# A two-block transformer kernel on one core: first strip cut into single row tiles, copies and a division of the first mixer in another order, the second mixer's gated unit ahead of its attention output strips

## The chip, the cores and the metric

One core of a Trainium2 chip runs the whole program once. The metric is the device time of that execution in microseconds (us). TensorE does the matrix products and the transposes (a transpose is a product with the identity), ScalarE (ACT) and VectorE (DVE) do what stands between them, GpSimd (POOL) some elementwise work and some loads, SyncE's queue (SP) the weight loads.

## The reference

The input x is 256 rows of 1024. The first block has two layers, each a gated feed-forward (2816 wide), a mixer, a cross attention to 256 memory rows and a second feed-forward. The second block mixes three branches behind three sigmoid gates, then has a feed-forward of 4096. What matters here, cut:

```python
x = x + 0.5 * swiglu(rms_norm(x, g[0]), ffn1_w_in[layer], ffn1_w_out[layer])
# first mixer (even): forgetting attention (eA, 8 heads) and differential attention (eB, 4 heads)
p = (p[:, :, 0] - lam * p[:, :, 1])            # eB: difference of two softmaxes, then rms norm of its output
mixed = concatenate([a_out, b_out]) @ w_out
# second block (one layer)
ya = swa_attention(...) @ w_o_swa              # branch 0
z = gelu(s5_ssm(u, ...)) @ w_glu
yb = (z[:, :512] * sigmoid(z[:, 512:])) @ w_o_ssm   # branch 1, behind the gated unit (glu)
yc = moba_attention(...) @ w_o_moba            # branch 2
mixed = sigmoid(g0) * ya + sigmoid(g1) * yb + sigmoid(g2) * yc
x = x + mixed @ w_out
```

## The kernel before

All products are in float32 and are made of three products of halves: each operand is split into a high part (fp32r) and the rest, and TensorE forms high x high, high x low and low x high (lines 424 to 426). The 256 rows are two row groups of 128 (t = 0, 1); the 1024 columns of an operand are eight tiles kt of 128.

**Weights.** They come in pieces, listed in order in `K.plan`. A full piece is 128 x 1024 elements, 512 KB. SP loads piece j into one of five raw buffers once the low half of piece j-5 is made (`sp_program`). ACT makes its high half (L1019) once TensorE is through with piece j-3, since there are three split buffers; DVE makes the low half (L1551). In each engine's program a call `weights(...)` stands two pieces ahead of the piece that TensorE is at. `Gemm.per` is how many row tiles kt of 512 columns a piece holds, two for a 512-column strip. A strip is a product with 512 output columns; strips alternate between pairs of PSUM banks, and a bank is opened again only when the engine that empties it has done so.

**Each engine's program is written out by hand**, in its own order, with semaphores between them. Work beside a strip stands "at piece p" of it.

**First feed-forward (f0).** At the start TensorE turns x (`norm_turns`, L489), ACT writes the turned high halves (`turned_halves`, L1052), DVE the low ones (`turned_lows`, L1624). Groups g = 0, 1 hold kt 0 to 3, groups 2 and 3 kt 4 to 7; groups 2 and 3 are turned after piece 0. The scale of each row comes from `x_squares` (ACT, L1040) and `row_rstd` (DVE, L1596 to L1611), then Silu (ACT, L1145) and the product (DVE, L1799), which TensorE turns (`turn`, L583) after the first piece of the next strip.

**First mixer (`even`).** The strips are bq, bk, bv, aq, ak, av, kv01, kv02, then the output projection; the attention items stand between their pieces. For the differential part: `diff_scores` (DVE), `diff_exps` (ACT), `blend` (DVE, L2046 to L2052), `prob_turn` (PE, L531), `probs` (ACT copy of the turned probabilities, L1112), `diff_weigh` (PE, L731), `diff_square` (ACT), `diff_sums` and `diff_weighed` (DVE, the division and the norm). For the other part: `score_a`, `item`, `item_exps`, `turn_a`, `probs`, `weigh_a` (PE, L559).

**Second mixer (`second`).** 40 steps s (list `MIXED`) carry the strips of keys, queries, gates and swa, with attention items at `SCORED_AT` and the state space at `DRIVEN_AT`. `keys_piece` makes, for each kt, one product for the keys in one bank and two for the values in a second bank. After step 39 TensorE runs moba0, glu1, glu0, moba1, ssm0, ssm1 and the projection so0, so1 with the turns of the mixed rows (L517) between them. The gated unit needs zin (Gelu of the state output, ACT L1468, high halves L1471, low halves DVE L2402), ssm0 and ssm1 need the unit's output, the turns need `gated_last` (DVE, L2316 and L2321), which needs POOL's sum of the other two branches (L2608).

Of the kernel before, what the change touches and what calls it, by code (L numbers as in the profile page):

```python
# [315 lines left out]
SWA_OUT, MOBA_OUT = 22, 34  # L316
LAM_INIT = 0.8 - 0.6 * math.exp(-0.3 * 0)


def gemms(K):  # L320

    S, G = K.S, {}
# [23 lines left out]
    for c in range(2):  # L346
# [6 lines left out]
        add(f"glu{c}", wide(hT), 4, ("w_glu_2", 0), 512 * c, lambda kt: S.alo.at(("o", "zin", kt)), True)  # L353
# [4 lines left out]
    for f in FFNS:  # L358
        for c in range(f.nch):
            cols = ((256 * c, 256), (f.F + 256 * c, 256)) if f.gated else ((512 * c, 512),)  # L360
            G[f"{f.name}up{c}"] = Gemm(f"{f.name}up{c}", both(hT), 8, (f.w_in, f.l), cols, normed(f.name))
    return G
# [29 lines left out]
def pe_program(K, G, A):  # L392
# [472 lines left out]
    def second():  # L865
# [11 lines left out]
        def keys_piece(name, n):  # L877
# [6 lines left out]
            for kk in range(4):  # L884
# [3 lines left out]
                if kt == 7:  # L888
                    ins.then_inc(*S.dense.done((name, 0)))
                open_bank(pair[1])  # L890
# [83 lines left out]
        gemm("moba0", *gated(2)[0])  # L974
        gemm("glu1", S.silu.at(("glu", 0)), S.silu.at(("glu", 1)))
        gemm("glu0", S.product.at(("glu", 0)), S.product.at(("glu", 1)))
        gemm("moba1", *gated(2)[1])
# [4 lines left out]
        gemm("ssm1", *gated(1)[1], None, {0: lambda: out_of(0, 0), 1: lambda: out_of(0, 1)})  # L982
        project_x("s", "so", "f4", (0, 1, 2, 3), {0: lambda: out_of(1, 0), 1: lambda: out_of(1, 1)})
# [19 lines left out]
def act_program(K, G, A):  # L1003
# [113 lines left out]
    def ffn(f, beside={}, extra={}, following=None, gain=0):  # L1117
# [10 lines left out]
        for c in range(f.nch):  # L1128
            for p in pieces(f"{f.name}up{c}"):
                if p == 1 and c:  # L1130
                    high(c - 1)
                if p == 1 and c == 0:
                    turned_halves(f.name, f.g0, K.hT, (2, 3))
                    x_squares(f.name, f.before, (1,))
# [55 lines left out]
    def even():  # L1190
# [63 lines left out]
        for p in pieces("av"):  # L1254
# [153 lines left out]
    def second():  # L1408
# [24 lines left out]
        def sigmoids(branch):  # L1433
            for c in range(2 * branch, 2 * branch + 2):
                for t in range(2):
                    gsl = K.gates[branch][:, t, 512 * (c % 2):512 * (c % 2) + 512]
                    act.wait_ge(*S.gate.at((c, t)))
                    E.activation(gsl, gsl, ACT.Sigmoid).then_inc(*S.gate.done((c, t, "open")))
        for s, (name, n) in enumerate(MIXED):
# [18 lines left out]
            if s in SCORED_AT:  # L1458
                i = SCORED_AT[s]
                item_exps("mA" if i >= 6 else "sA", i % 6)  # L1460
            if s == STRIP_END["gate2"]:
                sigmoids(0)
            if s == STRIP_END["gate3"]:
                sigmoids(2)
        zin = K.uT
        for J in range(4):
            act.wait_ge(*S.scan.at(("z", J)))
            E.activation(zin[:, J, :], zin[:, J, :], ACT.Gelu_apprx_tanh).then_inc(*S.act_own.done(("gelu", J)))  # L1468
        for J in range(4):
            act.wait_ge(*S.act_own.at(("gelu", J)))  # L1470
            E.activation(K.hT[0][:, J, :], zin[:, J, :], ACT.Copy).then_inc(*S.ahi.done(("o", "zin", J)))  # L1471
        strip("moba0")
# [6 lines left out]
        for m in range(2):  # L1479
            act.wait_ge(*S.product.at(("glu", m)))  # L1480
            E.activation(flat(K.hT, 4 + 2 * m, 2)[0], K.qT[:, 4 + 2 * m:6 + 2 * m, :].rearrange("p a b -> p (a b)"),
                         ACT.Copy).then_inc(*S.ahi.done(("o", "ys", m)))
        strip("moba1")
        strip("ssm0")
        for p in pieces("ssm1"):
            if p == 1:
                out_halves("s0", 0, (0,))
        project_x("s", "so", "f4", 88, (0, 1, 2, 3), {0: lambda: out_halves("s0", 0, (1,)), 1: lambda: out_halves("s1", 4, (0,)),
                                                      2: lambda: out_halves("s1", 4, (1,))})
# [25 lines left out]
    ffn(FFNS[0], {(2, 1): step_sizes, (3, 0): angles}, {  # L1515
# [21 lines left out]
def dve_program(K, G, A):  # L1537
# [238 lines left out]
    def ffn(f, beside={}, extra={}, following=None, gain=0, after=None):  # L1776
# [8 lines left out]
        for c in range(f.nch):  # L1785
            for p in pieces(f"{f.name}up{c}"):
                if p == 1 and c:
                    low(c - 1)
                if p == 1 and c == 0:
                    turned_lows(f.name, f.g0, K.hT, (2, 3))  # L1790
                if p == 2 and c == 0:
# [173 lines left out]
    def even():  # L1965
# [733 lines left out]
```

## Time and profile before

| | |
|---|---|
| median of 3 runs | 1695.1 us (1692.23 to 1695.7) |
| profiled execution, its own time | 1693.98 us |
| its span in the trace | 1692.7 us |
| TensorE busy | 1659.9 us (98%) |
| VectorE busy | 1101.6 us (65%) |
| ScalarE busy | 862.8 us (51%) |
| GpSimd busy | 237.2 us (14%) |
| mean granted TensorE clock | 0.995 of full |

Times in the trace are from the span's start. A line such as L1019 is a line of the kernel; where a helper is shared, many places have one line. In brackets stands how long the engine had been idle and what ended it. Matmuls overlap, so the spacing of their starts, and not their duration, is what one costs.

### The profile page before, as it was taken

How to read it: one execution, taken by the hardware profiler on the slowest of the kernel's cores; microseconds unless marked ns; L12 is line 12 of the kernel's file. 1: busy time of each engine (PE TensorE's matmuls, PEld its weight loads, DVE VectorE, ACT ScalarE, POOL GpSimd, SP SyncE). 2: the span in 40 equal slices, each digit the busy share in tenths (PEclk: the TensorE clock that was granted, in tenths of full speed). 3: DMA queues.
4: the chain of work that ended last, by engine and by line, in shares of the span. 5: the costliest groups of instructions: out<-in, count | busy, mean ns of one | idle time of the engine just before them, and what ended most of it. 6: DMA issues, size and time to landing. Idle time of an engine off the chain costs nothing.

```text
span 1692.7 us, 21342 instructions
## 1 busy us (share of the span) xinstructions
PE 1659.9 (98%) x8136; PEld 1377.7 (81%) x8136; DVE 1101.6 (65%) x1743; ACT 862.8 (51%) x1320; POOL 237.2 (14%) x343
## 2 busy tenths in 40 slices
PE   8999999999999999999999999999999999999997
PEld 6888887788888888888889888888898778788886
DVE  5766788757556556555776685655568887765555
ACT  5555557655555445444554455544444445554443
POOL 2499701000000000000000000000044442100000
PEclk9999999899999999999999999999999999999999
DMA  9566665434465555555654443555574444555552
GB/s 277 184 212 203 221 164 173 137 124 137 140 196 187 177 187 184 186 187 187 200 160 149 160 153 118 186 188 190 187 232 138 131 125 137 174 177 192 184 182 99
DMA packets 185216, 293.05 MB, mean 173 GB/s; under 512 B 13495, under 2 KB 106202, under 8 KB 184218
## 3 DMA queue, kind: packets, MB, share of 16 engines
q1 hardware_dynamic: 180256, 274.81, 50.8%
q0 software_dynamic: 4368, 16.29, 3.1%
q8 instruction: 64, 1.05, 0.2%
q10 hardware_dynamic: 490, 0.59, 0.1%
q14 instruction: 38, 0.31, 0.1%
HBM read 286.12 MB, written 5.25 MB: 172 GB/s over the span
## 4 chain that ended last, share of the span: by engine, by line
PE 91%; DVE 4%; ACT 3%; issue 1%; DMA 0%; SPq 0%; ACTq 0%; DVEq 0%
PE b L424 27%; PE b L426 26%; PE b L425 26%; DVE wlo L1551 2%; ACT whi L1019 2%; PE b L583 2%; PE b L546 1%; PE b L559 1%; PE b L929 1%; PE b L489 1%; PE b L792 1%; PE b L941 1%; PE b L808 1%; PE b L531 1%; PE b L505 1%
## 5 line engine op out<-in xcount | busy, mean ns | idle before, releaser
L1551 DVE TENSOR_TENSOR wlo<-raw,whi 128x1024 fp32r<-128x1024 f32 x522 | 653.5, 1254 | 482.9 <-ACT whi L1019 482.1
L1019 ACT ACTIVATE whi<-raw 128x1024 fp32r<-128x1024 f32 x522 | 549.9, 1055 | 586.9 <-PE b L426 584.9
L424 PE MATMUL b<-whi,hT 128*128 128x512 f32 (+1 forms) x1184 | 469.7, 397 | 5.0 <-DVE wlo L1551 3.5
L426 PE MATMUL b<-whi,hT 128*128 128x512 f32 (+1 forms) x1184 | 460.0, 388 | 0.0
L425 PE MATMUL b<-wlo,hT 128*128 128x512 f32 (+1 forms) x1184 | 459.1, 388 | 0.0
L424 PEld LDWEIGHTS b<-whi,hT 128*128 128x128 f32 x1184 | 223.3, 189 | 58.0 <-issue 9.7
L424 PE MATMUL b<-whi,oT 128*128 128x512 f32 x672 | 265.1, 394 | 0.5 <-ACT R L1478 0.3
L426 PE MATMUL b<-whi,oT 128*128 128x512 f32 x672 | 262.0, 390 | 0.0
L425 PE MATMUL b<-wlo,oT 128*128 128x512 f32 x672 | 261.7, 389 | 0.0
L426 PEld LDWEIGHTS b<-whi,hT 128*128 128x128 f32 x1184 | 223.2, 188 | 46.8
L425 PEld LDWEIGHTS b<-wlo,hT 128*128 128x128 f32 x1184 | 223.7, 189 | 42.5 <-issue 0.5
L426 PEld LDWEIGHTS b<-whi,oT 128*128 128x128 f32 x672 | 126.2, 188 | 26.6
L424 PEld LDWEIGHTS b<-whi,oT 128*128 128x128 f32 x672 | 126.3, 188 | 26.2 <-issue 0.9
L425 PEld LDWEIGHTS b<-wlo,oT 128*128 128x128 f32 x672 | 126.3, 188 | 25.4
L1099 ACT ACTIVATE R<-R,st 128x256 f32<-128x256 f32 (+1 forms) x96 | 43.5, 455 | 76.9 <-DVE st L1724 30.4
L424 PE MATMUL b<-hT,whi 128*128 128x256 f32 (+1 forms) x248 | 72.6, 293 | 0.7 <-DVE wlo L1551 0.7
L2591 POOL DMA_DIRECT2D biasB<-in_rel x1 | 0.9, 915 | 507.5 <-PE b L583 507.5
L425 PE MATMUL b<-hT,whi 128*128 128x256 f32 (+1 forms) x248 | 70.1, 283 | 0.0
L426 PE MATMUL b<-hT,wlo 128*128 128x256 f32 (+1 forms) x248 | 70.0, 282 | 0.0
L1145 ACT ACTIVATE biasA<-b,st 128x256 f32<-128x256 f32 x88 | 41.1, 474 | 44.1 <-PE b L426 42.8
L1632 DVE TENSOR_TENSOR oT<-b,oT 128x512 fp32r<-128x512 f32 x80 | 53.5, 683 | 10.0 <-ACT oT L1058 5.0
L2544 POOL DMA_DIRECT2D biasA<-in_alibi x1 | 0.5, 540 | 410.0 <-DVE biasB L1799 410.0
(308 smaller groups left out, 1755.7 us busy)
## 6 DMA issues: line engine op xcount, KB each, us to landing
raw<-in_ffn_w_in SPq DMA_DIRECT2D x352, 256.0 KB, 3.0
raw<-in_ffn_w_out SPq DMA_DIRECT2D x88, 512.0 KB, 3.3
raw<-in_w_ff SPq DMA_DIRECT2D x64, 512.0 KB, 3.4
raw<-in_w_in SPq DMA_DIRECT2D x40, 512.0 KB, 3.6
raw<-in_x_w_kv SPq DMA_DIRECT2D x32, 512.0 KB, 3.5
raw<-in_even_w_in SPq DMA_DIRECT2D x24, 512.0 KB, 4.2
raw<-in_odd_w_in SPq DMA_DIRECT2D x24, 512.0 KB, 3.8
raw<-in_x_w_q SPq DMA_DIRECT2D x16, 512.0 KB, 3.9
```

The source lines that it names most:

```text
L424: T.matmul(out, ah, bh, start=start, stop=False, skip_group_check=skip)
L425: T.matmul(out, ah, bl, start=False, stop=False, skip_group_check=skip)
L426: return T.matmul(out, al, bh, start=False, stop=stop, skip_group_check=skip)
L489: ins = T.transpose(banks[b][:, (2 * i + t) * P:(2 * i + t + 1) * P], src[:, t, kt * P:(kt + 1) * P], ident)
L505: ins = T.transpose(banks[b][:, i * P:(i + 1) * P], K.sqj[t][:, i * P:(i + 1) * P], ident)
L531: ins = T.transpose(banks[b][:, k * P:(k + 1) * P], src[:, k * P:(k + 1) * P], ident)
L583: ins = T.transpose(banks[b][:, (2 * i + t) * P:(2 * i + t + 1) * P], K.fa[(2 * c + t) % 4][:, col:col + P], ident)
L1019: E.activation(K.whi[j % NSPLIT][:, 0:n], K.raw[j % NRAW][:, 0:n], ACT.Copy).then_inc(*S.whi.done(j))
L1099: ins = E.activation(s3[:, h, :], s3[:, h, :], ACT.Exp, bias=nm[:, h:h + 1], accum_out=sm[h])
L1145: ins = E.activation(s[:, 0:256], bank[:, 0:256], ACT.Silu, scale=rs)
L1551: V.tensor_tensor(K.wlo[j % NSPLIT][:, 0:n], K.raw[j % NRAW][:, 0:n], K.whi[j % NSPLIT][:, 0:n].bitcast(F32), ALU.subtract).then_inc(*S.wl ...
L1632: V.tensor_tensor(lo, src, hi.bitcast(F32), ALU.subtract).then_inc(*S.alo.done(key))
```

## The change

1. f0's first strip has pieces of one row tile: eight of 128 x 512 instead of four of 128 x 1024. The high and low halves of group 0 come ahead of the weights' halves, those of group 1 behind piece 0's. Groups 2 and 3, the squares and `row_rstd` move to other pieces of the strip, and the load of the masks goes behind piece 6.
2. First mixer: the copies `probs("eB", 1)` and `probs("eA", 1)` on ACT move one piece earlier, ahead of `diff_exps(2)` and `item_exps("eA", 2)`; `diff_sums(1)` goes beside `diff_sums(0)` and `diff_weighed` one piece earlier on DVE.
3. `keys_piece` makes all four key products of a piece, then all value products.
4. Second mixer: Gelu and the halves of zin go into steps 30 (J = 0 to 2) and 37 (J = 3), into the tiles of mT. After step 39 the order is glu1, glu0, moba0, ssm0, moba1, ssm1; the two turns of the first half of the mixed rows stand in moba1 and ssm1, those of the second after the second and third piece of the projection. A one-element Sigmoid stands before the unit's Sigmoid.

```diff
+ZIN_AT = {30: (0, 1, 2), 37: (3,)}
-        add(f"glu{c}", wide(hT), 4, ("w_glu_2", 0), 512 * c, lambda kt: S.alo.at(("o", "zin", kt)), True)
+        add(f"glu{c}", wide(mT), 4, ("w_glu_2", 0), 512 * c, lambda kt: S.alo.at(("o", "zin", kt)), True)
+    G["f0up0"].per, G["f0up0"].n = 1, 8
...
@@ keys_piece (PE)
                 if kt == 7:
                     ins.then_inc(*S.dense.done((name, 0)))
+            for kk in range(4):
+                kt = 4 * n + kk
                 open_bank(pair[1])
...
@@ second (PE)
-        gemm("moba0", *gated(2)[0])
         gemm("glu1", S.silu.at(("glu", 0)), S.silu.at(("glu", 1)))
         gemm("glu0", S.product.at(("glu", 0)), S.product.at(("glu", 1)))
-        gemm("moba1", *gated(2)[1])
+        gemm("moba0", *gated(2)[0])
         gemm("ssm0", *gated(1)[0])
-        gemm("ssm1", *gated(1)[1], None, {0: lambda: out_of(0, 0), 1: lambda: out_of(0, 1)})
-        project_x("s", "so", "f4", (0, 1, 2, 3), {0: lambda: out_of(1, 0), 1: lambda: out_of(1, 1)})
+        gemm("moba1", *gated(2)[1], None, {1: lambda: out_of(0, 0)})
+        gemm("ssm1", *gated(1)[1], None, {0: lambda: out_of(0, 1)})
+        project_x("s", "so", "f4", (0, 1, 2, 3), {1: lambda: out_of(1, 0), 2: lambda: out_of(1, 1)})
...
@@ ffn (ACT)
-                if p == 1 and c == 0:
+                if c == 0 and p == (1 if f.before else 2):
                     turned_halves(f.name, f.g0, K.hT, (2, 3))
+                if c == 0 and p == (1 if f.before else 4):
                     x_squares(f.name, f.before, (1,))
@@ even (ACT)
             elif p == 1:
                 diff_square(0, 0)
+                probs("eB", 1)
                 diff_exps(2)
             elif p == 2:
-                probs("eB", 1)
                 query_sums(0)
...
             if p == 0:
                 head_squares("kv01", None, "ak")
+                probs("eA", 1)
                 item_exps("eA", 2)
             elif p == 1:
-                probs("eA", 1)
                 item_exps("eA", 3)
@@ second (ACT)
+            if s in ZIN_AT:
+                for J in ZIN_AT[s]:
+                    act.wait_ge(*S.scan.at(("z", J)))
+                    E.activation(zin[:, J, :], zin[:, J, :], ACT.Gelu_apprx_tanh).then_inc(*S.act_own.done(("gelu", J)))
...
+        E.activation(K.stat("warm", 2)[:, 1:2], K.stat("warm", 2)[:, 0:1], ACT.Sigmoid).then_inc(*S.act_own.done())
@@ start (ACT)
+    act.wait_ge(*S.copied_d.at("gains"))
+    turned_halves("f0", 0, K.hT, (0,))
     weights(0)
-    act.wait_ge(*S.copied_d.at("gains"))
-    turned_halves("f0", 0, K.hT, (0, 1))
-    x_squares("f0", None, (0,))
+    turned_halves("f0", 0, K.hT, (1,))
+    weights(1)
@@ ffn (DVE)
-                if p == 2 and c == 0:
+                if c == 0 and p == (2 if f.before else 6):
                     row_rstd(f.name)
@@ even (DVE)
                 item(0)
                 diff_sums(0)
+                diff_sums(1)
             elif p == 2:
                 item(1)
-            elif p == 3:
-                diff_sums(1)
                 diff_weighed()
@@ sp_program
-        elif j == 1:
+        elif j == 6:
             Q.dma_start(K.cst[:, P:CONST_N], D["consts"][:, P:CONST_N]).then_inc(*S.masks.done(0, step=16))
```

## Rows read from the trace of the kernel before

**Rows 1.** The page: busy time, the chain that ended last, one costly group.

```profile
PE 1659.9 (98%) x8136; PEld 1377.7 (81%) x8136; DVE 1101.6 (65%) x1743; ACT 862.8 (51%) x1320; POOL 237.2 (14%) x343
...
PE 91%; DVE 4%; ACT 3%; issue 1%; DMA 0%; SPq 0%; ACTq 0%; DVEq 0%
...
L1019 ACT ACTIVATE whi<-raw 128x1024 fp32r<-128x1024 f32 x522 | 549.9, 1055 | 586.9 <-PE b L426 584.9
```

**Rows 2.** Waits of TensorE, whole span: us in total, times, longest us.

```profile
PE b L424 <- DVE wlo L1551: 4.1, 3, 3.1
...
PE b L731 <- ACT R L1112: 3.4, 1, 3.4
PE b L559 <- ACT R L1112: 2.7, 1, 2.7
PE b L517 <- DVE M L2321: 1.5, 2, 0.9
PE b L424 <- DVE vsb L2295: 0.8, 1, 0.8
...
PE b L424 <- ACT R L1478: 0.3, 1, 0.3
```

**Rows 3.** Windows: length, busy PE PEld DVE ACT POOL, granted clock, DMA share, GB/s.

```profile
296.00:301.00 5.00, 5.00 (x20) 4.11 (x20) 4.34 (x8) 2.97 (x8) 0.00 (x0) 0.66 0.33 108
327.00:340.00 13.00, 10.43 (x42) 8.12 (x43) 11.12 (x28) 7.90 (x19) 0.00 (x0) 0.74 0.33 118
1395.00:1412.00 17.00, 17.00 (x85) 13.28 (x84) 12.70 (x19) 9.07 (x14) 7.12 (x7) 1.00 0.36 110
```

**Rows 4.** Timeline of the first strip: start us, duration us, what.

```profile
8.15 1.55 ACT L1052 ACTIVATE hT<-b,gcol 128x256 fp32r<-128x256 f32 x4
...
9.42 1.65 DVE L1624 SCALAR_TENSOR_TENSOR hT<-b,gcol,hT 128x256 fp32r<-128x256 f32 x4
...
10.39 0.77 PE L424 MATMUL b<-whi,hT 128*128 128x512 f32 x1 [3.09 <-DVE wlo L1551]
...
11.81 0.63 PE L424 MATMUL b<-whi,hT 128*128 128x512 f32 x1
...
20.60 0.39 PE L424 MATMUL b<-whi,hT 128*128 128x512 f32 x1
...
21.28 0.39 PE L424 MATMUL b<-whi,hT 128*128 128x512 f32 x1
```

**Rows 5.** Timeline around the first strip's end: scale, halves, product, turn.

```profile
21.04 0.15 DVE L1596 TENSOR_TENSOR st<-st 128x2 f32<-128x2 f32 x1
...
23.73 1.22 DVE L1551 TENSOR_TENSOR wlo<-raw,whi 128x1024 fp32r<-128x1024 f32 x1
...
25.63 0.88 DVE L1799 SCALAR_TENSOR_TENSOR biasB<-b,st,biasA 128x256 f32<-128x256 f32 x2 [0.68 <-ACT biasA L1145]
...
26.73 0.60 PE L583 MATMUL b<-cst,biasB 128*128 128x128 f32 x4
```

**Rows 6.** Timeline of the first mixer, strips av to kv02, three engines.

```profile
295.82 1.13 PE L731 MATMUL b<-M,R 128*128 128x128 f32 x8 [3.37 <-ACT R L1112]
...
297.20 0.88 DVE L2052 SCALAR_TENSOR_TENSOR R<-R,st 128x256 f32<-128x256 f32 x2
298.00 1.28 DVE L1670 TENSOR_TENSOR sqj<-b,st 128x512 f32<-128x512 f32 x2
...
302.36 0.48 PE L424 MATMUL b<-whi,mT 128*128 128x512 f32 x1
...
327.00 0.51 ACT L1099 ACTIVATE R<-R,st 128x256 f32<-128x256 f32 x1 [6.73 <-DVE st L2021]
```

**Rows 7.** Second mixer: turned rows on TensorE; ScalarE's table switch in gate2's step.

```profile
1478.21 0.79 PE L517 MATMUL b<-cst,M 128*128 128x128 f32 x4 [0.56 <-DVE M L2321]
...
1408.11 1.28 ACT L1429 ACT_TABLE_LOAD   x1
1409.57 1.37 ACT L1429 ACTIVATE biasB<-b,st 128x512 f32<-128x512 f32 x2 [0.18 <-PE b L426]
```

More of the change, by code:

```diff
@@ L1438, in sigmoids @@
                     E.activation(gsl, gsl, ACT.Sigmoid).then_inc(*S.gate.done((c, t, "open")))
+        zin = K.uT
         for s, (name, n) in enumerate(MIXED):
@@ L1460, in second @@
                 item_exps("mA" if i >= 6 else "sA", i % 6)
+            if s in ZIN_AT:
+                for J in ZIN_AT[s]:
+                    act.wait_ge(*S.scan.at(("z", J)))
+                    E.activation(zin[:, J, :], zin[:, J, :], ACT.Gelu_apprx_tanh).then_inc(*S.act_own.done(("gelu", J)))
+                for J in ZIN_AT[s]:
+                    act.wait_ge(*S.act_own.at(("gelu", J)))
+                    E.activation(K.mT[0][:, J, :], zin[:, J, :], ACT.Copy).then_inc(*S.ahi.done(("o", "zin", J)))
             if s == STRIP_END["gate2"]:
@@ L1464, in second @@
                 sigmoids(2)
[L1465 to L1472, printed above, removed]
+        E.activation(K.stat("warm", 2)[:, 1:2], K.stat("warm", 2)[:, 0:1], ACT.Sigmoid).then_inc(*S.act_own.done())
         strip("glu1")
@@ L1482, in second @@
                          ACT.Copy).then_inc(*S.ahi.done(("o", "ys", m)))
+        strip("moba0")
+        strip("ssm0")
         strip("moba1")
-        strip("ssm0")
         for p in pieces("ssm1"):
[L1486 to L1489, printed above, removed]
+            out_halves("s0", 0, (p,))
+        project_x("s", "so", "f4", 88, (0, 1, 2, 3), {2: lambda: out_halves("s1", 4, (0,)), 3: lambda: out_halves("s1", 4, (1,))})
     def row_loads():
@@ L1510, in act_program @@
     E.activation(K.stat("warm", 2)[:, 1:2], K.stat("warm", 2)[:, 0:1], ACT.Copy).then_inc(*S.act_own.done())
+    act.wait_ge(*S.copied_d.at("gains"))
+    turned_halves("f0", 0, K.hT, (0,))
     weights(0)
-    act.wait_ge(*S.copied_d.at("gains"))
-    turned_halves("f0", 0, K.hT, (0, 1))
-    x_squares("f0", None, (0,))
-    ffn(FFNS[0], {(2, 1): step_sizes, (3, 0): angles}, {
+    turned_halves("f0", 0, K.hT, (1,))
+    weights(1)
+    ffn(FFNS[0], {(0, 1): lambda: x_squares("f0", None, (0,)), (2, 1): step_sizes, (3, 0): angles}, {
         4: lambda: mem_squares(0), 6: lambda: second_row("m0", K.M), 7: mem_halves(0, (0, 1)), 8: mem_halves(0, (2, 3))})
@@ L1788, in ffn @@
                     low(c - 1)
-                if p == 1 and c == 0:
+                if c == 0 and p == (1 if f.before else 2):
                     turned_lows(f.name, f.g0, K.hT, (2, 3))
-                if p == 2 and c == 0:
+                if c == 0 and p == (2 if f.before else 6):
                     row_rstd(f.name)
@@ L2397, in second @@
             weights(K.at[name, n] + AHEAD)
+            for J in ZIN_AT.get(s - 1, ()):
+                dve.wait_ge(*S.ahi.at(("o", "zin", J)))
+                V.tensor_tensor(K.mT[1][:, J, :], zin[:, J, :], K.mT[0][:, J, :].bitcast(F32), ALU.subtract).then_inc(*S.alo.done(("o", "zin", J)))
         gated(0, 1, "swa")
-        strip("moba0")
-        for J in range(4):
-            dve.wait_ge(*S.ahi.at(("o", "zin", J)))
-            V.tensor_tensor(K.hT[1][:, J, :], zin[:, J, :], K.hT[0][:, J, :].bitcast(F32), ALU.subtract).then_inc(*S.alo.done(("o", "zin", J)))
-        gated(2, 0, "moba")
         strip("glu1")
@@ L2413, in second, with last_gates @@
             low_halves(K.hT, 4 + 2 * m, pair_of(K.qT, 4 + 2 * m), ("o", "ys", m))
-        strip("moba1")
-        gated(2, 1, "moba")
+        strip("moba0")
+        gated(2, 0, "moba")
         strip("ssm0")
+        for p in pieces("moba1"):
+            gated_last(0, p)
         for p in pieces("ssm1"):
             if p == 0:
-                gated_last(0, 0)
-                gated_last(0, 1)
-            else:
-                out_lows("s0", 0, (0,))
-        def second_piece():
+                gated(2, 1, "moba")
+            out_lows("s0", 0, (p,))
+        def last_gates():
             gated_last(1, 0)
-            out_lows("s0", 0, (1,))
             gated_last(1, 1)
-        project_x("s", "so", "f4", 88, (0, 1, 2, 3), {0: second_piece, 1: lambda: out_lows("s1", 4, (0,)), 2: lambda: out_lows("s1", 4, (1,))})
+        project_x("s", "so", "f4", 88, (0, 1, 2, 3), {0: last_gates, 2: lambda: out_lows("s1", 4, (0,)), 3: lambda: out_lows("s1", 4, (1,))})
     def end_gained(t, n):
@@ L2444, in dve_program @@
     preamble()
+    turned_lows("f0", 0, K.hT, (0,))
     weights(0)
@@ L2448, in mem_lows @@
         return lambda: turned_lows(f"m{l}", (5 * l + 3) * 8, K.mT, groups)
-    turned_lows("f0", 0, K.hT, (0, 1))
+    turned_lows("f0", 0, K.hT, (1,))
     ffn(FFNS[0], {(2, 2): trig_turns, (2, 3): trig_angles, (3, 1): trig_tables, (3, 2): trig_factors, (3, 3): input_matrices},
```

## The prediction, made blind

> **What bounds the kernel now.** I read the page first: TensorE is busy for 98% of the span and makes 91% of the chain that ended last, so whatever the other engines do beside it is free until TensorE waits for it [rows 1]. All of the change can gain is in TensorE's waits and in the time at which its clock was not fully granted. So the waits of TensorE came second [rows 2], and windows of granted clock third, since a wait can cost more than its length [rows 3]. Then I followed each wait in the timelines [rows 4 to 7]. The waits that the change touches are one of 3.1 at the first product, 3.4 and 2.7 in the first mixer (both for an ACT copy, L1112), 0.8 ahead of the first key product, and in the second mixer 1.5 (two, L517), 0.3 (L1478) and about 0.7 of the L1551 line. After the two long ones the clock fell: 0.66 granted over 5 us and 0.74 over 13 us, which is (1 - 0.66) x 5 = 1.7 us and (1 - 0.74) x 13 = 3.4 us lost [rows 3], levels 1.2 and 2.4 GHz mixed. So the mixer's two waits really cost 3.4 + 1.7 + 2.7 + 3.4 = 11.2 us, and the change stands or falls there.
>
> **First strip.** Now the first product starts at 10.39, held by the low halves of hT, which stand behind a full piece's high half on ACT and low half on DVE [rows 4]. Afterwards, with the gains copied, group 0's high halves start at about 6.8 (an estimate: 1.3 before the 8.15 of now, as the 1.06 of L1019 goes behind them) and take half of 1.55; its low halves half of 1.65; the low half of a half piece half of 1.22. That is 6.8 + 0.8 + 0.85 + 0.65 = 9.1 to 9.2: the first product comes 1.2 us earlier. But what is late next? A new piece is half as long, yet the three split buffers are as many, so ACT may make the high half of the next strip's first piece (the ninth) only when the sixth is done. Products cost 1.42 for the first three, slow (10.39 to 11.81), and 0.227 each later (20.60 to 21.28 is three) [rows 4]. Six slow products, eight transposes at about 0.15 and 30 products: 9.2 + 2.8 + 1.2 + 6.8 = 20.0. Then high half 1.05 [rows 1], low half 1.2, `row_rstd` 2.7 (21.04 to 23.73), one more low half 1.2, two products 0.9 [rows 5]: 27.0. TensorE wants to turn these products; it did so at 26.73 before, without a wait. So the 1.2 us turn into a wait of some 1.5 us at L583, and the strip is worth **+0.3**. Bounds: -1.2 if that chain is shorter than I make it; +2.0 if the clock falls in the new wait (1.7 was lost after the 3.4 wait, [rows 3]). The loads: 16 issues instead of 8, the masks' load behind twelve more of them, and five raw buffers half full. TensorE uses half a piece in 12 / 2 x 0.227 = 1.4 us, and the ninth piece's load is issued after the fourth low half, some 6 us ahead of its use; I cost that at nothing, and it stays in the upper bound.
>
> **First mixer, first wait.** `diff_weigh(1)` waits 3.37 until 295.82 for a copy that ACT does only behind `diff_exps(2)` and a weights' half [rows 6]. One piece earlier ACT is idle and the turned probabilities are there before TensorE finishes the piece, so the wait goes whole. What is late next is DVE: `blend(2)` ends at 297.20 + 0.88 = 298.1, and `head_scale` for ak at 298.00 + 1.28 = 299.3 [rows 6]. Neither is moved. TensorE would be through with its piece at 292.4 + 0.9 + 12 x 0.227 = 296.1, waits 2.0 us for the first, then for the second; four transposes of 0.45 after 299.3 the strip kv01 starts, at 299.75 instead of 302.36 [rows 6]: **-2.6**. Check: 3.4 + 1.7 - 2.4 of new waits = 2.7.
>
> **First mixer, second wait.** `weigh_a(1)` waits 2.7 for a copy that stood behind `item_exps("eA", 2)`; that one began at 327.00 after 6.73 us of idle ACT, for a maximum that DVE made late because the division and norm (`diff_weighed`) stood ahead of it [rows 6]. The copy now goes ahead of the exponentials and the division a piece earlier, beside a piece for which DVE has the low halves ready; I find DVE's item(2) some 5 us ahead of its need. ACT now stands waiting for TensorE's `turn_a(1)` with `item_exps(2)` queued behind it; these are needed one piece (2.8 us) and more after, and take 1.1. Wait and slow clock go: **-6.1**; at least 3 (only half goes), at most 6.6.
>
> **The clock after the 2.0 us gap.** No row shows a gap of 2.0 us. Below it is the gap of 0.9 in the second mixer (row of 1.5 in two), with no fall there; above it 2.7 with a fall. 2.0 is nearer to 2.7, and transposes around it keep TensorE short of work until 299.75, so I take one fall as after the first wait: **+1.7**; bounds 0 and 3.4.
>
> **Key products.** The wait of 0.8 is for the bank of the value products. Four key tiles of three products of 256 columns come ahead of it now, at about 0.12 each 1.4 us, more than the wait: **-0.9** (-0.5 to -1.0). The number of products is the same.
>
> **Second mixer.** Gelu and halves of zin leave the place ahead of the unit, so the 0.7 goes; the unit's Sigmoid finds its table loaded and has all of glu0 to be done in, so the 0.3 goes. moba0 (24 products at 0.227, 5.4 us) covers product and halves of the unit ahead of ssm0; moba1 covers `gated_last(0, ..)` and, before it, ssm0 covers POOL's sum. The turns get a piece more: M's first quarter is there some 1.7 us ahead of its turn. So the 1.5 of L517 goes, and with it the stretching of the turns themselves (four took 0.79 [rows 7] against 0.60 for four at L583 [rows 5]) and restarts, about 1.0 for all. Sum **-3.5**; at least 2.5 less one new wait of 0.5, at most 4.0. In steps 30 and 37 ACT gets three and one Gelu with their copies (about a third of a us each, 2.0 and 0.7) and a table load of 1.3 each; in steps 29 to 32 it is busy for 9.1 of 17 us [rows 3], and its high half there would end 0.3 later than now; DVE's three lows of 0.35 fall into idle time. I cost them at nothing. If the cover were gone, gate2's emptying would be 1 to 2 us late.
> A table switch costs 1.3 in this trace: the load starts at 1408.11 and takes 1.28, the next operation starts at 1409.57, and that only because it waited 0.18 for TensorE [rows 7].
> The Trainium skill ("ScalarE: Activation LUTs", section "What ACT_TABLE_LOAD costs") puts a switch to another set at about 2.66 us, load and drain; by it the estimate for this part would be -1.7 instead of -3.5. The trace does not agree for this kernel, so the sum goes by 1.3.
>
> **Sum.** +0.3 - 2.6 - 6.1 + 1.7 - 0.9 - 3.5 = -11.1. The profiled execution took 1693.98 (span 1692.7 and 1.3 around it), which gives 1682.9; the median of the runs is 1.1 above it, so I predict **1684.0**.
>
> **Rivals.**
> - *No fall of the clock in the mixer's gap*: -12.8, 1682.3. For it: the gap is shorter than both that were followed by one. 0.27.
> - *The first strip keeps its 1.2 us*: -12.6, 1682.5. For it: `row_rstd` is the only long link, and my links are rounded. 0.08.
> - *The first strip is starved or its wait slows the clock*: +2.0 there, -9.4, 1685.7. For it: the buffers hold less ahead than before; against it: 1.5 us is nearer to 0.9 than to 2.7. 0.12.
> - *The second wait goes only by half* (ACT held at the turn, DVE late with item 2): -8.0, 1687.1. 0.05.
> - *Switches dearer than here*: ScalarE would hold back gate2's emptying by 1.8 us, as it has two switches around three Gelus there: -9.3, 1685.8. This is the way the page's figure would turn it. The trace speaks against it. 0.03.
> - *Slower*: the slow clock does not end after 299.75. Between the pieces of kv01 and kv02 stand short products (L546, L559), and after the 2.7 wait the clock stayed low longer than after the 3.4 one [rows 3]. Eight pieces of 2.7 us at half rate instead of 1.7 us of loss: +22 - 1.7, total +9, 1704. It decides from 11.1 us more of loss, that is four pieces at half rate. Against it: kv01 ran at full clock from 302.36 on with the same mix. 0.03.
> - *No effect*: the waits come back elsewhere to the last us, as TensorE's other waits are set by DVE: within 0.2%. 0.03.
>
> **How the numbers follow.** The forecast case has 0.39. Within 0.2% (3.4 us) is about what a measurement of this kernel can tell from no change. Faster by more: all but the last two and some of the half-gone case, 0.92; same 0.04; slower 0.04. The range leaves out the last two and the extremes of terms at one time: low from -12.8 with the tail's 4.0 and the strip's -1.2 (about 1680), high from the half-gone wait with a second fall (about 1689).
>
> **What would show it.** Right: no wait of L731 and L559 for L1112; a wait of about 2 us of L531 for L2052 near 296; clock 1.00 where it was 0.74; kv01 starting some 2.6 us earlier and kv02 some 9 (7 with a fall); no wait of L517; first product near 9.2 and a wait of some 1.5 us of L583 for L1799 near 25. Wrong: clock below 1.00 through kv01 and kv02; waits of TensorE for L1019's pieces in the first 30 us; a wait of gate3's first products for ACT L1429.

## The result, and the profile after

The changed kernel takes **1688.85 us** (median of 5 runs, 1685.87 to 1690.48) against 1695.7 us before (5 runs, 1692.23 to 1695.94): a ratio of 0.9963 [0.9948, 0.9978]. It is faster by some 6 us; 11.1 had been forecast. The median is 4.9 us above the forecast of 1684.0, at the upper end of the range that the prediction works out (about 1680 to 1689). That it lies so near is luck: the upper end stood for a second wait that goes only by half, with a second fall of the clock, and neither came. The profiled execution is the slowest of the five runs (1690.48), so the marks below show rather more loss than a typical run has. Its span is 1688.7 us, 4.0 less than before, where the sum asked for 11.1.

First the page of the changed kernel, the lines that answer to [rows 1]. TensorE is as busy as before (98%), and both groups of halves have four members more.

```profile
PE 1659.2 (98%) x8136; PEld 1378.0 (82%) x8136; DVE 1103.4 (65%) x1747; ACT 865.0 (51%) x1326; POOL 236.6 (14%) x343
...
PE 93%; DVE 4%; ACT 2%; issue 1%; DMA 1%; ACTq 0%; SPq 0%; DVEq 0%
...
L1024 ACT ACTIVATE whi<-raw 128x1024 fp32r<-128x1024 f32 (+1 forms) x526 | 550.6, 1048 | 587.1 <-PE b L429 578.9
```

The waits of TensorE in the changed kernel, whole span (us in total, times, longest), beside [rows 2]. L427 to L429 are the products (L424 to L426 before), L586 the turn of an FFN's products (L583), L534 the turn of probabilities (L531), L1024 and L1558 the high and low halves of weights (L1019 and L1551).

```profile
PE b L492 <- DMA cst<-in_consts: 5.2, 1, 5.2
PE b L586 <- DVE biasB L1806: 3.7, 1, 3.7
PE b L427 <- DVE wlo L1558: 3.7, 3, 1.9
PE b L492 <- DVE x L1764: 3.4, 11, 0.4
PE b L534 <- DVE R L2059: 2.5, 2, 2.2
```

What was to go has gone: no wait for the copies of probabilities, none in the second mixer's tail, none for the bank of the value products. What was not on the list has come: 3.7 us at L586, in the first 32 us, and among the three waits for low halves a new one of 1.47 us. Waits for weight pieces in the first 30 us were one of the prediction's signs of being wrong.

Windows of the changed kernel (length; busy PE, PEld, DVE, ACT, POOL; granted clock; DMA share; GB/s), the mixer's beside [rows 3]:

```profile
20.00:25.00 5.00, 3.56 (x16) 2.63 (x14) 1.95 (x3) 1.70 (x3) 0.00 (x0) 1.00 1.09 201
25.00:30.00 5.00, 3.02 (x12) 2.18 (x12) 2.94 (x18) 1.65 (x2) 0.00 (x0) 1.00 1.07 374
30.00:35.00 5.00, 3.25 (x10) 2.56 (x11) 4.00 (x6) 3.91 (x6) 0.00 (x0) 0.61 0.91 320
35.00:40.00 5.00, 5.00 (x18) 3.98 (x17) 1.18 (x2) 1.06 (x1) 0.00 (x0) 0.71 0.64 205
305.00:310.00 5.00, 3.70 (x17) 3.05 (x18) 4.57 (x7) 5.00 (x10) 0.00 (x0) 0.76 0.37 125
325.00:340.00 15.00, 15.00 (x79) 11.69 (x79) 13.53 (x32) 8.03 (x17) 0.00 (x0) 1.00 0.34 108
```

In the kernel before, the four windows from 20 to 40 us show TensorE busy throughout at a clock of 1.00. Now it is busy for 14.8 of these 20 us, and the clock's fall costs 0.39 x 5 + 0.29 x 5 = 3.4 us more.

**Where the time went, by marks.** Taking the same instruction in both traces, the changed kernel's less the other's:

| stretch | mark | before | after | change | predicted |
|---|---|---|---|---|---|
| first strip | TensorE comes to the mixer's second weighing | 292.45 | 300.35 | +7.9 (+8.07 at the marks before it) | +0.3 |
| first mixer | a product behind kv02 | 340.05 | 341.14 | -7.0 | -7.0 |
| key products | from 1250.00 (1251.23 after) to | 1350.05 | 1350.05 | -1.2 | -0.9 |
| second mixer | a product behind it | 1559.91 | 1555.75 | -4.2 | -3.5 |

So one term carries the miss, with 7.8 us too much; the last two gave 1.0 us more than forecast. The timeline of the changed kernel at the end of its first strip (start, duration, what, idle before and its releaser), where [rows 5] had no wait at the turn:

```profile
22.65 1.06 ACT L1024 ACTIVATE whi<-raw 128x1024 fp32r<-128x1024 f32 x1 [1.85 <-DMA raw<-in_ffn_w_in]
...
25.02 0.50 PE L427 MATMUL b<-whi,hT 128*128 128x512 f32 x1 [1.47 <-DVE wlo L1558]
...
27.44 0.23 DVE L1618 SCALAR_TENSOR_TENSOR st<-st 128x1 f32<-128x1 f32 x2
...
28.33 1.06 ACT L1024 ACTIVATE whi<-raw 128x1024 fp32r<-128x1024 f32 x1 [4.62 <-DMA raw<-in_ffn_w_in]
29.41 1.28 ACT L1151 ACT_TABLE_LOAD   x1
...
30.70 0.84 ACT L1151 ACTIVATE biasA<-b,st 128x256 f32<-128x256 f32 x2
31.21 0.88 DVE L1806 SCALAR_TENSOR_TENSOR biasB<-b,st,biasA 128x256 f32<-128x256 f32 x2 [0.56 <-ACT biasA L1151]
...
31.75 1.29 PE L586 MATMUL b<-cst,biasB 128*128 128x128 f32 x4 [3.71 <-DVE biasB L1806]
...
32.69 0.78 PE L427 MATMUL b<-whi,hT 128*128 128x512 f32 x1
```

Read it from the bottom: the turn waits for the product, the product for the Silu, and the Silu had its factor (27.6) and its bank (28.0) but stood on ScalarE **behind** the high half of the tenth weight piece, which waited 4.62 us for a transfer. The profile names VectorE as the releaser of the turn; the cause is a load three steps back.

### The profile page after: what moved, and what is told of

Its sections match the earlier page's. It is cut to its first block, busy times and chain, and to the rows that moved or that the text cites. A ratio compares the mean times of both kernels' runs of the same rounds, so it can differ in the third digit from the quotient of the medians.

```text
span 1688.7 us, 21364 instructions
## 1 busy us (share of the span) xinstructions
PE 1659.2 (98%) x8136; PEld 1378.0 (82%) x8136; DVE 1103.4 (65%) x1747; ACT 865.0 (51%) x1326; POOL 236.6 (14%) x343
## 4 chain that ended last, share of the span: by engine, by line
PE 93%; DVE 4%; ACT 2%; issue 1%; DMA 1%; ACTq 0%; SPq 0%; DVEq 0%
PE b L427 27%; PE b L429 27%; PE b L428 27%; PE b L586 2%; PE b L549 2%; DVE wlo L1558 1%; PE b L562 1%; PE b L492 1%; PE b L934 1%; ACT whi L1024 1%; PE b L534 1%; PE b L795 1%; PE b L946 1%; PE b L811 1%; PE b L508 1%
## 5 line engine op out<-in xcount | busy, mean ns | idle before, releaser
L1558 DVE TENSOR_TENSOR wlo<-raw,whi 128x1024 fp32r<-128x1024 f32 (+1 forms) x526 | 654.3, 1247 | 479.6 <-ACT whi L1024 479.0
L1024 ACT ACTIVATE whi<-raw 128x1024 fp32r<-128x1024 f32 (+1 forms) x526 | 550.6, 1048 | 587.1 <-PE b L429 578.9
L427 PE MATMUL b<-whi,hT 128*128 128x512 f32 (+1 forms) x1184 | 470.6, 397 | 4.3 <-DVE wlo L1558 3.7
L429 PE MATMUL b<-whi,hT 128*128 128x512 f32 (+1 forms) x1184 | 459.9, 388 | 0.0
L427 PEld LDWEIGHTS b<-whi,hT 128*128 128x128 f32 x1184 | 223.6, 189 | 57.6 <-issue 9.9
L427 PE MATMUL b<-whi,oT 128*128 128x512 f32 x672 | 264.8, 394 | 0.0
L429 PE MATMUL b<-whi,oT 128*128 128x512 f32 x672 | 261.9, 390 | 0.0
L429 PEld LDWEIGHTS b<-whi,hT 128*128 128x128 f32 x1184 | 223.2, 189 | 46.9
L429 PEld LDWEIGHTS b<-whi,oT 128*128 128x128 f32 x672 | 126.1, 188 | 26.6
L427 PEld LDWEIGHTS b<-whi,oT 128*128 128x128 f32 x672 | 126.2, 188 | 25.4
L427 PE MATMUL b<-hT,whi 128*128 128x256 f32 (+1 forms) x216 | 62.8, 291 | 0.0
L428 PE MATMUL b<-hT,whi 128*128 128x256 f32 (+1 forms) x216 | 61.0, 282 | 0.0
L429 PE MATMUL b<-hT,wlo 128*128 128x256 f32 (+1 forms) x216 | 61.0, 282 | 0.0
```

The source lines that it names most:

```text
L427: T.matmul(out, ah, bh, start=start, stop=False, skip_group_check=skip)
L428: T.matmul(out, ah, bl, start=False, stop=False, skip_group_check=skip)
L429: return T.matmul(out, al, bh, start=False, stop=stop, skip_group_check=skip)
L1024: E.activation(K.whi[j % NSPLIT][:, 0:n], K.raw[j % NRAW][:, 0:n], ACT.Copy).then_inc(*S.whi.done(j))
L1558: V.tensor_tensor(K.wlo[j % NSPLIT][:, 0:n], K.raw[j % NRAW][:, 0:n], K.whi[j % NSPLIT][:, 0:n].bitcast(F32), ALU.subtract).then_inc(*S.wl ...
```

## The experiments

All were timed in 5 rounds (e8 has four runs, e11 eight), each ratio against runs of the kernel before from the same session, whose medians were 1694.88 to 1695.7. "Strip" is the change's first part, in which the first strip goes in eight pieces of one row tile.

| run | us (range) | ratio to before |
|---|---|---|
| changed kernel | 1688.85 (1685.87-1690.48) | 0.9963 [0.9948, 0.9978] |
| e1 strip undone | 1681.14 (1680.16-1683.38) | 0.9919 [0.9905, 0.9932] |
| e2 strip alone | 1701.53 (1696.53-1702.46) | 1.0032 [1.0020, 1.0045] |
| e3 masks early | 1684.40 (1683.47-1684.74) | 0.9935 [0.9923, 0.9948] |
| e4 ten half places | 1688.44 (1687.72-1689.25) | 0.9961 [0.9948, 0.9973] |
| e5 GpSimd's loads late | 1683.48 (1681.84-1685.23) | 0.9930 [0.9917, 0.9942] |
| e6 both e3 and e5 | 1683.92 (1682.93-1685.72) | 0.9933 [0.9921, 0.9946] |
| e7 only the first tile split | 1681.15 (1679.62-1682.46) | 0.9914 [0.9900, 0.9928] |
| e8 e1 and the blend earlier | 1681.06 (1680.26-1682.06) | 0.9916 [0.9902, 0.9929] |
| e9 e7 and an early Silu | 1681.81 (1681.34-1683.61) | 0.9925 [0.9913, 0.9938] |
| e10 e7, e8's blend, early Silu | 1682.88 (1681.47-1684.27) | 0.9929 [0.9916, 0.9941] |
| e11 second mixer alone | 1689.60 (1685.21-1692.10) | 0.9972 [0.9961, 0.9982] |
| e12 first mixer alone | 1687.17 (1685.53-1687.82) | 0.9952 [0.9940, 0.9965] |

### The strip taken out, and the strip alone

e1 is the changed kernel without this line and the edits that go with it on ScalarE, VectorE and SyncE; e2 is the kernel before with them.

```diff
-    G["f0up0"].per, G["f0up0"].n = 1, 8
```

> The changed kernel with only its first strip put back as it was before (four pieces of two row tiles, old order at the start, masks' load behind piece 1). Theory (the first strip loses 8 us, because the ninth and tenth weight pieces land late, and the other three edits gain 12.2): 1695.7 - 12.2 = 1683.5 us, span near 1680.5, no wait of more than 0.5 us between the first product and 200 us. Rival (the strip's loss is the price of cutting the start anywhere, and part of it is in the later edits' new positions): 1686 to 1689. The wait for blend(2) near 296 should still be about 2.0 to 2.2 us and be followed by a stretch at lower granted clock.

> The kernel before with only the first strip's part of the change. Theory: 8 us slower than before in a profile, so about 1703.5 us (1701 to 1705); waits of TensorE of about 1.5 us before the ninth piece and 3.7 us at the turned products, granted clock near 0.83 between 20 and 40 us. Rival (the loss needs the other edits): 1695 to 1697.

Both came out on the same side. Without the strip the rest gives 0.9919, so the strip costs about 7.5 us in the changed kernel (0.0044 of 1695) and 5 to 7 us by itself. By itself it is slower than no change. e1 came 2.4 us under the expected 1683.5. In its profile TensorE waits nowhere between the first product and 200 us, and not for the product (biasB) at the turn; the wait of 2.15 us for the blend and the lower clock behind it (0.67) are there as expected.

e2's time is as expected, but its waits are shared out in another way than in the changed kernel: 2.93 us ahead of the ninth piece and 1.39 at the turn, with a clock of 0.91 between 20 and 40 us, where 1.5, 3.7 and 0.83 had been expected. Its profile is of its fastest run (1696.53, the others 1700.88 to 1702.46).

### The masks' load

```diff
-        elif j == 6:
+        elif j == 1:
```

> The changed kernel with the masks' load (452 KB) put back behind piece 1 from behind piece 6. Theory A (five raw buffers that hold half pieces keep the loads from running ahead, and the DMA engines stand half idle from 11 to 17 us): the masks fill part of that idle time, pieces 8 and 9 land about 1 us earlier (452 KB at the 360 GB/s of the full stretches is 1.3 us), 1686 to 1688.5. Theory B (the masks' load in front of pieces 7 to 9 is the cause): the waits for pieces 8 and 9 go, and with them the slow clock: 1681 to 1683. Theory C (the number of issues on the queue is the cause): no change, 1688 to 1690, or a little slower.

The time fell by 4.5 us, some 60% of the strip's cost, to 1684.40. That lies between the values of theories A and B and bears out neither alone; C is out. The clock stays at 1.00 up to 300 us. ScalarE's wait for the tenth piece in e3's timeline, and the turn's in its waits, are about half of what they were:

```profile
24.29 1.06 ACT L1024 ACTIVATE whi<-raw 128x1024 fp32r<-128x1024 f32 x1 [1.95 <-DMA raw<-in_ffn_w_in]
```

```profile
PE b L586 <- DVE biasB L1806: 2.0, 1, 2.0
```

### Twice as many places for half pieces

The eight half pieces lie two to a buffer, so that as many bytes are in flight as before, with a semaphore for each of the ten places.

```diff
+def raw_of(j):
+    return (j // 2, 512 * (j % 2)) if j < 8 else ((j - 4) % NRAW, 0)
...
-            act.wait_ge(*S.loaded[j % NRAW].at(j))
+            act.wait_ge(*S.loaded[j % 10].at(j))
```

> The changed kernel, but the eight half pieces of the first strip use the two halves of the raw buffers as ten places, so that the loads may run as far ahead in bytes as before; number of issues, masks' load and all orders are as in the changed kernel. Theory A (depth of the ring in bytes): pieces 8 and 9 land in time, DMA rate between 11 and 17 us at 300 GB/s or more, the wait at the turned products is down from 3.7 to about 1.5 us, the clock stays up: 1681 to 1684. Theories B and C (masks' place, number of issues): no change, 1688 to 1690.

The time did not change (1688.44), so theory A is out. TensorE's wait ahead of the ninth piece fell to 0.20 us, but the tenth piece, issued earlier, at 13.6 and 14.6 us instead of 16.8 and 17.2, still arrived only for ScalarE at 27.73, after a wait of 4.79 us: its second load took 13.1 us to land. The ring holds fewer bytes in the changed kernel, but that is not by itself what costs.

### GpSimd's own loads

GpSimd issues 1.6 MB of loads of its own from the moment at which the second weight piece lands: two rows of 128 KB spread over the partitions, `b_re` and `b_im` in four pieces of 64 KB, and `mem` in two of 512 KB. Here they wait for the thirteenth piece.

```diff
-    pool.wait_ge(*S.loaded[1].at(1))
+    pool.wait_ge(*S.loaded[12 % NRAW].at(12))
     small_loads()
```

> The changed kernel with one wait moved: GpSimd's own loads (two small rows of 128 KB, the four 64 KB pieces of b_re and b_im, the 1 MB of mem) start when the thirteenth weight piece has landed (about 30 us) instead of the second (9.8 us). Theory C, these loads lie in the DMA queues together with the eighth to tenth pieces and are what makes them late (rates of 96 to 181 GB/s at 12 to 16 us and 20 to 24 us while the DMA engines were busy): the ninth and tenth pieces land without a wait of ScalarE over 1 us, the first strip ends by about 27 us and the time is 1682 to 1684.5. Theory M, only the masks' load behind the seventh piece makes them late: 1687.5 to 1689.5, with the wait of 4 to 5 us for the tenth piece still there.

> The changed kernel with both moved: the masks' load back behind the second piece, GpSimd's loads behind the thirteenth. If the two collisions are the whole loss of the strip in eight pieces, the strip keeps the 1.2 us of its earlier first product and the time is 1679.5 to 1680.5, below the 1681.1 of the changed kernel without its strip. If eight small pieces cost something by themselves (sixteen issues, half as much in flight in five places), it stays at 1682 to 1684.5. If GpSimd's loads don't matter, 1684 to 1685, as with the masks alone.

Theory C held: 1683.48, 5.4 us less, and ScalarE waits 0.6 us in all for weights instead of 7.4 (first 40 us). Theory M, the masks alone, is out. e5 moves all of GpSimd's loads at once, so which of them holds the weights back is not shown. The loads that SyncE issued between 12 and 22 us, one line of the DMA view from each kernel (count, KB each, median us from issue to landing): the changed kernel,

```profile
raw<-in_ffn_w_in SPq DMA_DIRECT2D x8, 256.0 KB, 9.9
```

e5, with GpSimd's loads out of the way,

```profile
raw<-in_ffn_w_in SPq DMA_DIRECT2D x8, 256.0 KB, 3.2
```

and the kernel before, in the same stretch:

```profile
raw<-in_ffn_w_in SPq DMA_DIRECT2D x4, 256.0 KB, 6.8
```

The tenth piece's two loads were issued at 16.8 to 17.8 us in the changed kernel and took 8.8 and 11.1 us:

```profile
raw<-in_ffn_w_in SPq DMA_DIRECT2D x1, 256.0 KB, 8.8
raw<-in_ffn_w_in SPq DMA_DIRECT2D x1, 256.0 KB, 11.1
```

Issued at 17.3 to 18.2 in e5 they took 2.8 and 3.0. The ninth piece's, issued at 14.2 and 14.8, took 6.3 and 7.9 in the changed kernel and, issued at 13.5 and 13.9, 3.2 and 3.5 in e5. The kernel before has long landings too: its second piece of the next strip took 8.1 and 9.0 us, but it was issued at 9.6 and 10.1. There the pieces that TensorE needs by 27 us had all been issued by 12 us, ahead of GpSimd's large loads (16.2 to 20.6). In the changed kernel the ninth piece is issued behind GpSimd's two rows of 128 KB (9.9 to 11.1 us), and the tenth among its large loads (15.4 to 19.8 us), behind `b_re`. The Trainium skill ("DMA: Bandwidth & Descriptors", section "Issuing engines are not separate DMA queues") says that transfers started by any engine run on the same 16 DMA engines and interleave; by that rule the weights should be slowed by GpSimd's loads though they have a queue of their own. The trace agrees, with 9.9 against 3.2 us.

e6 missed its lower value: moving the masks as well brought nothing more (1683.92). ScalarE has no wait for the ninth and tenth pieces' loads, and yet the turn waits. Its timeline, all engines:

```profile
20.81 1.06 ACT L1024 ACTIVATE whi<-raw 128x1024 fp32r<-128x1024 f32 x1 [0.41 <-PE b L429]
...
23.05 0.15 DVE L1603 TENSOR_TENSOR st<-st 128x2 f32<-128x2 f32 x1
...
25.84 1.28 ACT L1151 ACT_TABLE_LOAD   x1 [2.60 <-DVE st L1618]
...
27.13 0.84 ACT L1151 ACTIVATE biasA<-b,st 128x256 f32<-128x256 f32 x2
...
28.18 0.94 PE L586 MATMUL b<-cst,biasB 128*128 128x128 f32 x4 [1.97 <-DVE biasB L1806]
```

This is nearly the chain that the prediction had drawn (high half behind the sixth piece, low half, row factor, product), with TensorE through with its products at 26.2. Where the prediction put a further low half (1.2 us) ahead of the products, the trace has the table load (1.28 us) and the first Silu. The chain ends at 28.2 instead of 27.0, so the earlier first product turns into a wait at the turn, and more than that: e6 is 2.4 us slower than e1 by the ratios, whose intervals overlap. The profiles say the same. The mixer's first weighing starts at 285.77 in e6, at 291.66 in the changed kernel, and at 282.91 to 283.60 in four of the five profiles with the old strip (before, e8, e11, e12). So some 2.2 to 2.9 us of the strip's loss have nothing to do with loads. The fifth, e1, has 285.30: marks of single profiles scatter by some 2 us here.

### Only the first tile split

```diff
-    G["f0up0"].per, G["f0up0"].n = 1, 8
+    G["f0up0"].starts, G["f0up0"].n = (0, 1, 2, 4, 6, 8), 5
```

> The changed kernel with its first strip in five pieces: one row tile, one row tile, then three pieces of two; the masks' load behind the third piece, GpSimd's loads when the third has landed, the squares and the row factor as in the kernel before. If the loss comes from many small pieces in a ring of five places and from the late masks, this keeps the earlier first product (9.2 us against 10.4) and loses nothing: 1679.5 to 1680.5. If any split of the first pieces is given back in the loads behind them, 1681 to 1683.

The edits that go with this line: the masks' load stands behind the third piece, GpSimd's loads wait for the third instead of the second, and the squares and the row factor stand at other pieces. So the run tests these together.

1681.15, and e1 has 1681.14. ScalarE has no wait for a load behind 13.9 us, and TensorE's first wait for low halves is 2.1 us instead of 3.4; what it gives back is this line of e7's waits, which e1 does not have:

```profile
PE b L588 <- DVE biasB L1808: 1.4, 1, 1.4
```

The end of this strip is set by the row factor's chain, so the earlier start brought nothing.

### The table load taken out of the chain

In e9 ScalarE computes a Silu of one column behind the last squares, in e7's kernel. In e10 the next section's blend is added.

```diff
+                    if not f.before:
+                        E.activation(K.stat("warm", 2)[:, 1:2], K.stat("warm", 2)[:, 0:1], ACT.Silu).then_inc(*S.act_own.done())
```

> The first strip in five pieces (one, one, two, two, two row tiles) and one added operation: ScalarE computes a Silu of one column behind the last squares, so that the table is loaded (1.28 us) while ScalarE would wait for the row factor. The chain behind the first strip is row factor, table load, silu, product, turn; without the load in it the turn's wait of 1.4 us in the five-piece kernel goes: 1679.7 to 1680.2, against 1681.15. If the earlier load only delays ScalarE's high halves and the wait stays with them: 1681 to 1682.

The rival held: 1681.81. The load moved as meant, and the chain began later by as much:

```profile
19.67 1.28 ACT L1144 ACT_TABLE_LOAD   x1
20.96 0.20 ACT L1144 ACTIVATE st<-st 128x1 f32<-128x1 f32 x1
21.07 2.00 ACT L1026 ACTIVATE whi<-raw 128x1024 fp32r<-128x1024 f32 x2
...
23.29 0.15 DVE L1607 TENSOR_TENSOR st<-st 128x2 f32<-128x2 f32 x1
...
26.09 0.84 ACT L1155 ACTIVATE biasA<-b,st 128x256 f32<-128x256 f32 x2 [3.02 <-DVE st L1622]
```

In e7 the two high halves start at 19.69 and the row factor at 21.93; here at 21.07 and 23.29, both 1.4 us later. The 1.28 us left one place of the chain and came back in another, ahead of its first link.

The load and what follows it take 1.29 us (19.67 to 20.96), and 1.30 in the second mixer of the changed kernel (1402.55 to 1403.85). The Trainium skill ("ScalarE: Activation LUTs", section "What ACT_TABLE_LOAD costs") puts a switch at about 2.66 us; the measurement decides, and it is half of that here.

### The blend ahead of the low halves

```diff
                 head_rstd("a", 16, 64, None, "ak")
+                blend(2)
             elif p == 2:
-                blend(2)
                 head_scale("ak", 8, 64, False, "a", "aq")
```

> The changed kernel with the first strip as in the kernel before, and one step moved: the third blend of the mixer ahead of VectorE's next low halves, directly behind the chain of the row factors. TensorE's wait ahead of the turn of probabilities falls from 2.15 us to about 1.0. If the clock's fall behind that wait (1.7 us) goes with it: 1678.0 to 1679.0. If the clock falls in any case: 1679.7 to 1680.5. If the low halves that are now 1.2 us later stop TensorE instead: 1681 to 1682.

> The five-piece strip, the early Silu and the third blend ahead of the low halves together. If the two gains are real and add up (1.3 us at the first strip, 1.35 us at the mixer by the records): 1678.2 to 1679.2. If one of them lies within what the runs scatter and is given back elsewhere: 1680 to 1681.

The profile of e8 shows the gap of 2.15 us split into two, and the clock at 1.00 in every window around it:

```profile
296.86 0.63 PE L533 MATMUL b<-cst,R 128*128 128x128 f32 x4 [1.03 <-DVE R L2056]
298.60 1.16 PE L507 MATMUL b<-cst,sqj 128*128 128x128 f32 x8 [1.11 <-DVE sqj L1674]
```

From turn to turn it saves 1.35 us against e1 (288.81 to 311.30, and 290.76 to 314.60), but the idle time is the same (1.03 + 1.11 against 2.15), and e12 below, which has the unsplit wait and no fall of the clock, takes 22.52 us for the same stretch, e8 22.49. So the 1.35 us are the clock's. In both profiles with the split wait (e8, e10) the clock stayed up, in eight of nine with the unsplit one it fell; two are too few to show that splitting helps. The medians (1681.06 against 1681.14) show no gain. By its number the third case of e8's expectation came, but the low halves do not stop TensorE (their waits are 3.5 us in all, 3.2 of them ahead of the first product). Nor did e10, with 1682.88, add anything up: it is no faster than e7, its base, at 1681.15, and the early Silu is in it as well. e1, e7 and e8 beat both kernels, and can't be told from one another, nor from e9 (1681.81).

### The two mixers by themselves

e11 and e12 are the kernel before with one of the other two parts each; e12's core is this.

```diff
                 diff_square(0, 0)
+                probs("eB", 1)
                 diff_exps(2)
             elif p == 2:
-                probs("eB", 1)
```

> The kernel before with the second mixer's part alone (the order of the key products, the gated unit directly behind the attention strips). By the prediction's terms -4.4 us: 1691. By the marks of the two traces -5.3 us: 1690. If the part were worth nothing by itself and its gain came with the mixer's: 1694 to 1696.

> The kernel before with the first mixer's part alone (two copies and the division in another order). By the prediction's terms -7.0 us: 1688.4, with a wait of about 2.2 us ahead of the third turn and a clock fall behind it. If the copies' new places cost something that the other parts hide: 1690 to 1692.

-5.4 us and -7.8 us; together -13.2, and e1, which has both, gives -13.7. The parts add up within what the runs can tell (about 2 us). e12's profile holds two lines that were not expected. The wait ahead of the third turn is there as in all the others, and the clock stays up behind it. The turn in its timeline, and the window behind it (columns as above):

```profile
298.19 0.63 PE L531 MATMUL b<-cst,R 128*128 128x128 f32 x4 [2.15 <-DVE R L2052]
```

```profile
300.00:305.00 5.00, 5.00 (x30) 4.22 (x29) 2.60 (x3) 4.02 (x7) 1.09 (x2) 1.00 0.61 189
```

The same two of e1, whose instructions are the same there:

```profile
299.95 1.09 PE L533 MATMUL b<-cst,R 128*128 128x128 f32 x4 [2.15 <-DVE R L2056]
```

```profile
300.00:305.00 5.00, 5.00 (x22) 4.55 (x23) 3.27 (x4) 4.03 (x7) 0.00 (x0) 0.67 0.61 186
```

## Why the prediction was wrong in one step

- **First strip, the loads** (predicted: "I cost that at nothing", strip +0.3, bounds up to +2.0; measured for the strip: +8.07 by marks, +5 to +7.7 by e1 and e2, of which some 5 us for the loads by e5 and e6). This is the step that failed. The reasoning was that the ninth piece's load is issued "some 6 us ahead of its use". The distance is right (issued at 14.2 and 14.8, wanted by ScalarE at 20.8 in e6), but it suffices only with a landing time of under 6 us, and none was read for this stretch; it was 6.3 and 7.9 us for the ninth piece, and 8.8 and 11.1 for the tenth, which the prediction does not speak of. Two things were overlooked. GpSimd's large loads lie at 15 to 21 us in both kernels, and the change moved the weights' issues from ahead of them in among them (e5). The masks' load was moved behind seven pieces, where it lands among the same pieces (e3); it has ten more issues ahead of it, not the twelve that the prediction counts. It takes the two together: with either of them out of the way 60 to 75% of the loss goes (0.9935 and 0.9930, of the 0.9963 and 0.9919 at the ends), and the second then brings nothing more (e6). What is left in e6 stands under "First strip, the rest".
- **What a late load costs.** The bound of +2.0 counted one fall of the clock and no wait for a load. What came was one load that held up the low halves (1.47 us) and one that held the Silu in ScalarE's queue (3.71 us): 5.2 us of TensorE idle between 20 and 40 us, and 3.4 us for the clock, less 1.2 us for the earlier start. The 0.7 us that are left to +8.07 lie ahead of 20 us: eight turns and what follows them took 1.56 us there at the slow spacing (11.87 to 13.43), 0.79 before (14.91 to 15.70). The rival "starved, or its wait slows the clock" named both, as alternatives and at +2.0; both happened, the fall right behind the wait.
- **First strip, the rest** (predicted: 1.2 us earlier, given back at the turn, +0.3). Mis-sized too, by over 1 us. The first product came at 9.15 us as worked out, and the wait at the turn is there without any trouble of loads, 1.97 us in e6 against 1.5 forecast. The links were short by 1.2 us together: the sixth piece ends at 20.8 instead of 20.0, with the turns at the slow spacing, and the table load and the Silu stand between the row factor and the product, where the sum had a low half. So the turn starts at 28.18, 1.5 us later than before (26.73), where +0.3 was forecast.
- **First mixer, both waits** (-2.6, -6.1). Right. The waits at the two weighings are gone, one of 2.16 us for the blend took their place, and kv01's first product is at 308.06, 2.4 us earlier once the strip's 8.07 is taken off. The window that had 0.74 has 1.00. That the sum is met to a tenth (-7.0) is in part luck: both profiles are one draw of the clock's falls each, as the last section shows, and e12 alone gave -7.8.
- **The clock after the 2.0 us gap** (+1.7). Right for the profiled execution: 0.76 over 305 to 310 and 0.90 over the next 5 us are 1.7 us. As a rule it was too firm, as e12 shows; below.
- **Key products** (-0.9, bounds -0.5 to -1.0): -1.2. **Second mixer** (-3.5): -4.2, a little over its bound of 4.0; -5.4 for both by e11, where 4.4 were forecast. No L520 wait is left, the turns take 0.60 instead of 0.79, and the Gelus with their table load (1402.55 to 1405.7) left gate2's emptying at 1409.57, where it was [rows 7]. The forecast of 1.3 us for a table switch held, 1.30 there.
- **The sum.** With +8.07 in the place of +0.3, and nothing else changed, it gives -3.3; the span fell by 4.0.

Not tried: the row factor made still earlier. VectorE has 2.8 us of work for it and between low halves no gap of that length from 15 us on in e6, so that it would need another engine or the squares ahead of the first products.

## What to carry to other kernels

Smaller first pieces start the first product sooner but move every later load behind whatever else is on its way; before splitting, list the transfers of all queues in that stretch with their issue times, and take the landing time from there, not from a quiet stretch. An operation that waits for nothing late can still be late by its place in an in-order queue: ask for each wait what stands behind it. And find the chain that sets the stage's end first: where that is a factor computed beside the products, an earlier start of the products brings nothing, as e7 shows here.

## What the runs showed of the hardware

- **The clock's fall behind a wait is not certain.** Behind the same wait of 2.15 us it fell in e1 (0.67 over 5 us) and not in e12 (1.00); behind the first weighing's 3.38 us it fell in the kernel before (0.66) and not in e11 (1.00 from 295 to 310), which differs only from 1250 us on, nor in e2 (3.39 us, 1.00 up to 325), which differs only in the first strip. Behind the turn's waits of 1.97 and 1.98 us in e3, e5 and e6 it stayed at 1.00 up to 40 us; behind 3.88 us in e4 it cost 1.7 us (0.71 and 0.95 over 5 us each), behind 3.71 us in the changed kernel 3.4. Of the eight runs of e11, the one with a mean granted clock of 0.998 has a span of 1683.9 us, the others 0.994 to 0.997 and 1686.9 to 1690.8. The Trainium skill ("TensorE: Matmul & The Clock Gate", section "Part 1: The HAM clock gate") says that the number of slow matmuls at a kernel's start varies from run to run of one kernel. The trace agrees for the first products: e1, e11 and e12 have the same ones, and TensorE starts 11 of them at a slow spacing (0.43 us or more) in e1 and 6 in e11 and e12. So a fall is a term with a chance, of 0 to 3.4 us here, and a profile shows one draw of it.
- **Landing time depends on what else is under way**: 256 KB in 9.9 us in the changed kernel and in 3.2 us in e5 (medians over the same 10 us). The DMA rate was 49 to 231 GB/s in the quarter-microseconds from 12 to 15 us in the changed kernel, where e5 had 188 to 376 and the kernel before 336 to 373.
